# Weight copies that wait for the sampled tile's pieces, rows around tile 8's residual, and tile 5's choosing four steps later

**Profiler page.** How to read it: one execution, slowest core, us unless ns; L and a number is a source line. 1 busy time by engine, 2 the same in 40 slices (tenths; PEclk the granted TensorE clock), 3 DMA queues, 4 the chain that set the end, 5 groups by cost and what they waited for, 6 DMA issues and landing times.

```text
span 4368.3 us, 45609 instructions
## 1 busy us (share of the span) xinstructions
PE 3378.0 (77%) x15950; PEld 2727.4 (62%) x15950; DVE 3019.7 (69%) x6719; ACT 1055.0 (24%) x2476; POOL 1780.5 (41%) x1503
## 2 busy tenths in 40 slices
PE   2557988786866775666576899999996998868798
PEld 2446977686865775656465677677774656545563
DVE  0233385878788868876698688688796776777752
ACT  0113131212131212121696133232340110000013
POOL 4000002323334544454223555555554665666640
PEclk8668998788878888777666999999998999989899
DMA  9314436676667886778677999999999999999970
GB/s 294 101 40 163 155 130 248 231 274 229 269 225 255 321 337 233 254 285 306 246 257 283 364 383 382 364 387 364 368 372 366 378 383 395 397 388 385 392 296 18
DMA packets 434399, 1258.24 MB, mean 288 GB/s; under 512 B 62039, under 2 KB 179319, under 8 KB 406506
## 3 DMA queue, kind: packets, MB, share of 16 engines
q0 software_dynamic: 209232, 762.41, 46.7%
q1 hardware_dynamic: 210554, 421.53, 26.8%
q10 hardware_dynamic: 14384, 71.40, 4.2%
HBM read 1194.11 MB, written 86.15 MB: 293 GB/s over the span
## 4 chain that ended last, share of the span: by engine, by line
PE 20%; DMA 17%; ACT 4%; DVE 4%; POOL 4%; issue 2%; ACTq 1%; SPq 0%; DVEq 0%; POOLq 0%
PE pbank L2019 13%; DMA expert_rows<-in_peer_v_dram,slot_data 7%; DMA expert_rows<-in_peer_u_dram,slot_data 6%; DMA v_blocks<-in_peer_v_dram 4%; POOL expert_rows L339 4%; ACT late_sb L2135 2%; PE pbank L1987 2%; PE pbank L2004 2%; PE pbank L2048 2%; ACT late_sb L2137 1%; DVE expert_rows L401 1%; DVE late_sb L2285 1%; ACTq L2136 1%; SPq L1910 0%; PE pbank L2054 0%
## 5 line engine op out<-in xcount | busy, mean ns | idle before, releaser
L339 POOL DMA_INDIRECT expert_rows<-in_peer_u_dram,slot_data x1088 | 1356.4, 1247 | 2190.7 <-DVE slot_data L401 1318.2
L401 DVE CUSTOM_DVE_ANT_0 expert_rows<-expert_rows,c_three 128x1024 f32<-128x1024 f32 x1088 | 1297.3, 1223 | 370.8 <-DMA expert_rows<-in_peer_u_dram,slot_data 357.7
L2019 PE MATMUL pbank<-v_blocks,w_chunks 128*128 128x512 f32 x3072 | 1398.7, 613 | 163.8 <-DMA v_blocks<-in_peer_v_dram 107.5
L2019 PEld LDWEIGHTS pbank<-v_blocks,w_chunks 128*128 128x128 f32 x3072 | 941.4, 310 | 567.9 <-issue 204.5
L2285 DVE SCALAR_TENSOR_TENSOR late_sb<-expert_rows,slot_data,late_sb 128x1024 f32<-128x1024 f32 x320 | 411.4, 1285 | 162.8 <-DMA expert_rows<-in_peer_v_dram,slot_data 156.5
L339 POOL DMA_INDIRECT expert_rows<-in_peer_v_dram,slot_data x320 | 371.9, 1162 | 213.9 <-DVE late_sb L2285 156.2
L2004 PE MATMUL pbank<-late_sb 128*128 128x128 f32 x1536 | 272.8, 338 | 92.2 <-ACT late_sb L2137 56.1
L2004 PEld LDWEIGHTS pbank<-late_sb 128*128 128x128 f32 x1536 | 249.7, 244 | 139.2 <-issue 130.1
L1081 PE MATMUL mbank<-att_sc,att_pT 128*128 128x128 f32 (+1 forms) x672 | 133.8, 382 | 192.3 <-DVE att_sc L1680 168.8
L2297 DVE TENSOR_SCALAR late_sb<-iota,slot_rows 128x128 f32<-128x128 f32 x768 | 220.6, 375 | 60.1 <-ACT slot_rows L2126 47.9
L1081 PEld LDWEIGHTS mbank<-att_sc,att_pT 128*128 128x128 f32 (+1 forms) x672 | 124.4, 287 | 199.1 <-issue 173.3
(11 more groups left out here) (404 smaller groups left out, 4149.2 us busy)
## 6 DMA issues: line engine op xcount, KB each, us to landing
w_ring<-relaid_weights SPq DMA_DIRECT2D x168, 1024.0 KB, 7.5
v_blocks<-in_peer_v_dram SPq DMA_DIRECT2D x256, 512.0 KB, 11.2
w_chunks<-spread_weights SPq DMA_DIRECT2D x64, 768.0 KB, 22.9
spread_weights<-weight_stage ACTq DMA_DIRECT2D x12, 2048.0 KB, 10.2
spread_weights<-late_sb ACTq DMA_DIRECT2D x12, 2048.0 KB, 10.7
late_sb<-relaid_weights ACTq DMA_DIRECT2D x20, 1024.0 KB, 9.7
expert_rows<-in_peer_u_dram,slot_data POOLq DMA_INDIRECT x1088, 8.2
w_ring<-in_w_in_dram SPq DMA_DIRECT2D x9, 1024.0 KB, 11.9
```

The source lines that it names most:

```text
L339: nc.gpsimd.indirect_dma_start(rows[:, n % RING, :], None, u_tab if kind == "u" else v_tab, bass.IndirectOffsetOnAxis(ap=idx[:, at:at + 1] ...
L401: nc.vector.tensor_tensor_reduce(out=rows[:, n % RING, :], in0=rows[:, n % RING, :], in1=c[:, i % 3, :], scale=1.0, scalar=0.0, op0=ALU.mu ...
L2019: m = t_.matmul(bank[2 * i + b][:, :], wc[:, k % 3, i * P:(i + 1) * P, r], vb[:, n % 4, b * 512:(b + 1) * 512], start=(e == 0), stop=(e == ...
```

**Timings so far.**

| | us |
|---|---|
| median of 3 runs (4373.21 to 4386.17) | 4376.49 |
| the profiled execution | 4370.02 |
| its span, first to last instruction | 4368.3 |
| busy: PE, DVE, POOL, ACT | 3378.0, 3019.7, 1780.5, 1055.0 |
| barrier between the halves | about 2098 |

**Computes.**

```python
out = jnp.concatenate([att, dn], axis=-1) @ w_out      # attention and gated DeltaNet
h = h + mix
# PEER: 8 heads, top 16 of 128 keys twice, top 16 of their 256 sums
expert = e1 * N_KEYS + e2
gate = jax.nn.softmax(sc, axis=-1)
act = jax.nn.gelu(jnp.einsum('td,thkd->thk', xb, u_tab[expert]))
h = h + jnp.einsum('thk,thkd->td', gate * act, v_tab[expert])
h = h + (p_l @ ple_in) * sigmoid(rmsnorm(h) @ ple_gate)
```

**Change tried.** Three edits, apart from blank lines.

- **Copies.** POOL waits, before the first relay copy, until `ws_used` has counted nine pieces. That is when PE has used the `kv` piece of tile 0.
- **Rows around the residual.** Tile 8's table gets two more points, `r` and `e`, with weight 8.0 each. At `r` DVE takes eight dots before the two residual additions. At `e` it takes eight dots after them. The other points of tile 8 give up 16 dots: `a` 12 to 10, `d` 4 to 3, `t1` 3 to 2, `z1` 5 to 4, `z2` 9 to 8, `t3` 4 to 2, `z4` 4 to 3, `z5` 4 to 2, `y` 18 to 16, `k` 13 to 10. Points `f` (5), `t2` (3), `z3` (5), `t4` (3), `t5` (2) and `l` (4) keep theirs. The other tiles' tables are unchanged.
- **Choosing.** Tile 5's twelve sub-steps stand at steps 4 to 15 instead of 0 to 11.

```diff
-            TOP_AT[(_i - 5) * 16 + (3 if _i > 5 else 0) + 3 * _b + _x] = (_i, _b, _x)
+            TOP_AT[(_i - 5) * 16 + (3 if _i > 5 else 4) + 3 * _b + _x] = (_i, _b, _x)
...
+        if e == ALLT - 1:
+            points.update(r=8.0, e=8.0)
...
-            f = 1.0 if name == "l" else done / total
+            f = min(1.0, done / total + 1e-9)
...
+                pool.wait_ge(s["ws_used"], W_USED["kv", 0, 0])
                 wv = a["w_in"][0].rearrange("(k p) n -> p k n", p=P)
...
+                feed(ALLT - 1, "r")
                 for n in range(2):
                     residual(ALLT - 1, P, n)
+                feed(ALLT - 1, "e")
```

**Effect.** New time over old: 0.9828, so faster.

The changed kernel takes 4303.78 us (median of 4 runs, 4300.51 to 4305.37), the kernel before 4380.40 us in the runs beside it (4373.21 to 4386.17). The ratio is 0.9828, 95% interval 0.9808 to 0.9847. That is 67 to 84 us faster. The forecast was 4329 us with 4306 to 4353 as its range: the direction was right, the size was not, and the time lies 2 us under the range. A second set of five runs gave 0.9827 (0.9807 to 0.9847).

What follows compares the result with a forecast made beforehand. No engine was busy throughout; stage waits bound it: PE for pieces, DVE for gathered rows, ACT in steps 0 to 8. Copies -47, rows -15, choosing +14 sum to -48 us from 4376.5: 4329 us, range 4306 to 4353.

Steps and rivals of the forecast that it cites:

- Then PE goes through: Tile 0 projections without waits for pieces: `kv` ends at 92.2 us instead of 140.8, 48.6 us earlier.
- Copies, the rest of the term: Tile 0: moving the relay copies behind `kv` makes everything after it earlier, -47 us, bounds -49 to -25.
- The 2 us for disturbance: Tile 0: allowance for DVE working beside POOL's issuing of copies, 2 us; by the row 3 us at most.
- rival 3: Tile 0: pieces stay late without the copies, one wait for `q` pieces remains; 4351 us, chance 0.09.
- The bounds of this term: Copies, tile 0: -49 with all three waits gone and no disturbance, -25 if one wait of 25 us stays.
- Rivals 3 and 4: Tile 0 pieces stay late, 4351 us, 0.09; copies too late for tile 1's first piece, 4390 or more, 0.03.
- Forecast 15: Tile 8: sixteen dots moved around the last residual give -15 us, bounds -20 to -4.
- five dots at 2.0 us each: Tile 8, points `y`, `k` (and `l`): five dots fewer where DVE is late, -10 us.
- seven at next to nothing: Tile 8, `d` and other `t` and `z` points: PE or ACT equally late, seven dots save about 1 us.
- Rival 2: Tile 8 gives nothing: DMA engines, not DVE, hold it and `e` lengthens the half; 4340 us, chance 0.10.
- Forecast +14: Second half: later choosing makes DVE reach step 16 14 us later, passed on in full; bounds 0 to +22.
- Rival 1: Steps 9 to 15: gather waits hide the later choosing; 4315 us, chance 0.15.

Runs made afterwards that it cites:

- both experiments on the clock: Kernel before with PE's tile 0 waits filled by `ident` products: 4379.28 us, 0.9991; changed kernel with a pause put ahead of `q`: 4326.03 us, 0.9878.

**Why the forecast missed.**

**Which step failed.** "Then PE goes through: 58.3 + 9.65 + 2 x 7.09, and 10.0 us for `kv`". The waits were rightly taken out, but the products between and behind them kept the durations that they had behind waits. For `q` and `w_ab` those were durations at the 1.2 GHz level (granted clock 0.50), for the last of `dn` and the first of `kv` partly so (0.73 and 0.56). Taken from the trace after, `dn` is 1.3 us shorter (25.2 to 23.9), `q` 6.8, `w_ab` and `kv` 3.5: 11.7 us. With 48.7 us of waits that is 60.4, and 60.9 were measured at the end of `kv`; the remaining 0.5 is an earlier start of `dn`. The earlier trace rows held the hint: 64 instructions of `dn` in 15.57 us, which is 7.8 for 32, and then 9.65 us for the 32 behind a wait. The Trainium skill, "TensorE: Matmul & The Clock Gate", section "What's actually happening", states the rule that was not weighed: the gate's default is 1.2 GHz, and activity releases it. The traces agree: 0.50 behind the waits, 1.00 in unbroken work, in both experiments on the clock.

**Copies, the rest of the term.** The 2 us for disturbance were not needed: 60.9 us at `kv`, 60.6 at the residual. The copies ended near 173 us, not 185. With POOL's copies beside it, the 222 DVE instructions from `kv`'s end to the residual are busy for 69.7 us against 69.2 before, in a stretch of 170.6 against 170.3 us. So the sharing of SBUF interfaces, of which the Trainium skill, "GPSIMD Engine Reference", section "Key points", warns, cost at most some tenths of a microsecond in tile 0. One figure in rival 3 is off: 12.60 MB in 3330 packets of 174 ns are 22 bytes per ns and engine, not 24; nothing else used it. The bounds of this term, -49 to -25, were its real fault: the upper gain was "all three waits and no disturbance", as if a wait could cost no more than its own length. Rivals 3 and 4 are out: no wait for a piece is left in tile 0, and the copies are done 93 us ahead of their use.

**Rows.** Forecast 15, measured 16 to 18 in the trace after, 14 to 27 alone. The size was nearly right, and partly by luck. The working priced five dots at 2.0 us each by the waits for rows that stood before them, and seven at next to nothing. In the pair of profiles before and after, the waits for rows did not shrink (37.8 and 37.7 us), and what the moved dots fill is idle time of DVE, 9.6 us ahead of the additions and 8 at the barrier. That is close to 16 dots at DVE's own 1.15 us, 18.4 us. But one pair can't settle it. From tile 7's residual to the last dot of the half, the waits for rows are 33.4 to 40.1 us in the four profiles without the moved dots and 27.2 to 33.1 us in the seven with `r` and `e`. The stretch up to the second half's first dot takes 212.8 to 216.0 us in those four and 190.5 to 197.6 us in the seven, 15 to 26 us less. So the filled idle time is the sure part. That the waits shrink as well, as the prediction had it, is likely, and no experiment separates the two. `e` costs 1.4 us by the barrier, forecast 2. Rival 2 is out.

**Choosing.** Forecast +14, measured +13.7 at step 16 and +12.6 at the end. The parts were less good than the sum, so that the total fits is partly luck. Steps 0 to 3 are 5.2 us shorter (forecast 2): the earlier trace rows, by which ACT sets the pace, cover steps 4 to 8 only, and in steps 0 to 3 of the kernel before DVE was the busier, 101.0 of 113.5 us against ACT's 95.8. Step 4, in which choosing now begins, takes 33.0 us instead of 27.3, and steps 0 to 8 together are 2.0 us longer. Steps 9 to 15 take 124.5 us, forecast 127. At the softmax DVE waits 0.38 us for ACT, not 2. Rival 1 is out.

**The base.** The forecast added 6.5 us to the sum, because the profiled execution of before lay so far below the median. Over 20 runs the kernel before gave 4363.70 to 4387.90, so that execution was one of its faster ones. The profiled execution after is at its own median (4303.94 and 4303.78). The miss of 25 us is then 15 from the copies (62.3 us at tile 7's residual against 47), 1.4 each from the other two terms, and 7 from the base. Of the 15, 11.7 are the clock and 2 the disturbance; the rest is not assigned.

**What to carry over.**

Waits of TensorE like those here (9 to 25 us) cost their length and also what the granted clock loses: the products behind them must be priced at both levels, and a removed wait gives back the second part too. Sixteen dots moved into idle time of VectorE gained about their own duration, five more in the next gap nothing that can be seen, because later dots then waited for their rows: look whether the engine or its supply sets the pace. Whether a wait has shrunk has to be read from more than one profile. Test each edit of a bundle alone: here two of three carried everything, and the kernel without the third is 10 to 13 us faster.

**Not expected of the hardware.**

- The same fp32 products take almost twice as long behind a wait: 32 instructions of 128x64 in 7.09 us at a granted clock near 0.50 and in 3.68 us behind uninterrupted work; 16 of 128x256 in 6.39 or 6.46 us against 3.65. The 16 of 128x64 that end tile 0's `kv` take 2.00 us in every case: before as well, the granted clock was back at 1.00 by then (138.8 to 140.8 us).
- A queue of 256-byte packets beside one of copies got 0.83 MB in the time of 12.60 MB. The eight transfers of the `q` pieces landed a median 20.9 us after their request beside the copies, and 4.7 us without them. SP took 61.83 us to issue these eight (from 54.88 us on) beside the copies, and 8.78 us without them.
- Executions of one kernel differ by up to 31 us (4278.75 to 4309.50), more than the 0.3% on which the forecast reckoned. In the profiles the differences arise in the tiles with gathers and in the `v_tab` blocks, while tile 0's residual lies between 248.3 and 250.5 us in all eight profiles with the copies placed as in the changed kernel. A term of ten microseconds is better read from its own stage than from the end. Where this spread comes from stays open.
